# Order of S5 and retention work on VectorE in pass 1 of a hybrid decoder layer

**Trace summary.** One profiled execution on the slowest core, in us unless ns is written; L12 is line 12 of the kernel. 1 busy time (PEld: TensorE's weight loads), 2 busy tenths in 40 slices (PEclk: granted clock), 3 DMA queues, 4 the chain that ended last, 5 costly groups with the idle time before them and its releaser, 6 DMA issues.

```text
span 1189.4 us, 31754 instructions; the slowest of 8 cores (1175.5 to 1189.4 us)
## 1 busy us (share of the span) xinstructions
PE 1036.4 (87%) x12388; PEld 764.2 (64%) x12388; DVE 536.7 (45%) x1032; ACT 399.7 (34%) x880; POOL 259.1 (22%) x266
## 2 busy tenths in 40 slices
PE   0529577788979689999999999899999999999997
PEld 0416244454654578888888886577777777777773
DVE  4514666577687546774544431223333222232222
ACT  1204448745654324444344441122112222211110
POOL 2713533443444323432222220000000000000000
PEclk9959888887998889999999999999999999999999
DMA  9992347964593947334975599512222221122100
GB/s 173 173 173 77 90 92 144 198 138 83 126 190 77 163 114 183 108 115 141 220 189 154 137 178 216 124 46 81 81 83 80 78 66 63 63 69 71 59 28 35
DMA packets 115922, 139.21 MB, mean 117 GB/s; under 512 B 53032, under 2 KB 74152, under 8 KB 115776
## 3 DMA queue, kind: packets, MB, share of 16 engines
q0 software_dynamic: 26608, 45.62, 24.1%
q1 hardware_dynamic: 84272, 84.88, 24.0%
q10 hardware_dynamic: 4896, 6.69, 1.7%
HBM read 144.23 MB, written 38.54 MB: 154 GB/s over the span
## 4 chain that ended last, share of the span: by engine, by line
PE 73%; DVE 8%; DMA 7%; issue 4%; POOL 3%; another core or an unknown queue 2%; SPq 1%; ACT 1%; DVEq 0%; POOLq 0%; ACTq 0%
PE PS L1061 17%; PE PS L1075 17%; PE PS L954 5%; PE PS L914 5%; PE PS L932 5%; DMA arena<-w_down 4%; PE PS L641 3%; PE PS L621 3%; PE PS L980 3%; PE PS L999 2%; DVE arena L1431 2%; DMA arena<-xin 2%; PE PS L651 2%; PE PS L1091 1%
## 5 line engine op out<-in xcount | busy, mean ns | idle before, releaser
L1061 PEld LDWEIGHTS PS<-arena 128*128 128x128 bf16 x4352 | 244.3, 98 | 3.5
L1061 PE MATMUL PS<-arena 128*128 128x128 bf16 x4352 | 245.8, 219 | 0.0
L1075 PE MATMUL PS<-arena 128*128 128x512 bf16 x960 | 209.5, 379 | 0.0
L1075 PEld LDWEIGHTS PS<-arena 128*128 128x128 bf16 x960 | 93.3, 98 | 110.0
L1390 ACT ACTIVATE arena<-PS 128x512 bf16<-128x512 f32 x136 | 77.7, 594 | 125.6 <-PE PS L1061 85.7
L1147 ACT ACTIVATE arena<-PS,arena 128x128 bf16<-128x128 bf16 x256 | 93.1, 481 | 71.0 <-PE PS L595 55.6
L2209 POOL TENSOR_TENSOR arena<-arena 128x1 f32<-128x1 f32 x17 | 9.3, 549 | 477.0 <-DVE arena L1963 465.3
L1929 DVE TENSOR_TENSOR arena<-arena 128x512 bf16<-128x512 bf16 x136 | 56.4, 423 | 113.2 <-ACT arena L1390 112.2
L1956 DVE TENSOR_TENSOR arena<-PS,arena 128x1024 f32<-128x1024 f32 x16 | 19.6, 1224 | 187.4 <-PE PS L1075 171.2
L1398 ACT ACTIVATE arena<-arena 128x1024 bf16<-128x1024 f32 x16 | 16.9, 1057 | 253.0 <-DVE arena L1959 253.0
L641 PE MATMUL PS<-arena 128*128 128x512 bf16 x272 | 67.0, 403 | 22.4 <-DMA arena<-w_in 22.4
(11 more groups left out here) (200 smaller groups left out, 1519.5 us busy)
## 6 DMA issues: line engine op xcount, KB each, us to landing
arena<-xin SPq DMA_DIRECT2D x34, 512.0 KB, 7.1
x1d<-arena SPq DMA_DIRECT2D x17, 512.0 KB, 4.4
arena<-x1d SPq DMA_DIRECT2D x17, 512.0 KB, 4.4
arena<-w_in POOLq DMA_DIRECT2D x4, 2048.0 KB, 28.2
arena<-w_ada POOLq DMA_DIRECT2D x8, 1024.0 KB, 11.6
arena<-w_up POOLq DMA_DIRECT2D x8, 1024.0 KB, 12.5
arena<-w_down POOLq DMA_DIRECT2D x4, 2048.0 KB, 44.7
yout<-arena SPq DMA_DIRECT2D x16, 512.0 KB, 2.9
```

The source lines that it names most:

```text
L1061: ins = e.matmul(bank(2 + i % 4)[:, fi * 128:(fi + 1) * 128], lhsT=wup[k][:, f * 128:(f + 1) * 128], rhs=hT2[T % 2][:, k, :], start=k == 0 ...
L1075: ins = e.matmul(bank(b + hf), lhsT=hid2[T % 2][:, f, :], rhs=wdn(f)[:, hf * 512:(hf + 1) * 512], start=i == 0, stop=i == 31)
```

**Timings so far.**

| what | value |
|---|---|
| time, median of 3 runs | 1188.07 us (1187.91 to 1192.34) |
| the profiled execution | 1190.95 us, span 1189.4 us on its slowest core |
| TensorE busy | 1036.4 us (87% of the span) |
| VectorE busy | 536.7 us (45%) |
| ScalarE busy | 399.7 us (34%) |
| GpSimd busy | 259.1 us (22%) |
| chain that ended last | TensorE 73%, VectorE 8%, DMA 7%, issue 4%, GpSimd 3% |

**Computes.**

```python
h = rms_norm(x, norm1_g) * (1 + sc1) + sh1
q, k, v, g, u, gate_r, gate_s = split(h @ w_in)
q, k = rotary(q), rotary(k) * dk ** -0.5
scores = einsum('bnihd,bnjhd->bnhij', qc, kc) * decay      # chunks of 128 tokens
ret = scores @ v + inter-chunk part from the running state # 4 heads
ret = rms_normalize(ret) * silu(g)
ssm = s5(u, ...)            # diagonal complex state space scan, gelu, gate
merged = sigmoid(gate_r) * (ret @ w_br) + sigmoid(gate_s) * (ssm @ w_bs)
x = x + gt1 * (merged @ w_out)
h2 = rms_norm(x, norm2_g) * (1 + sc2) + sh2
x = x + gt2 * (square(relu(h2 @ w_up)) @ w_down)
y = rms_norm(x, norm_f_g)   # and the new retention and S5 states
```

**Patch.** In the loop over the tiles of pass 1, VectorE's S5 state write-out, input sums, first decode products and the copy of the decode states move from right after the rotation to behind the masked scores of T-1, the gating of T and the normalised rows of T+2. The modulation step `mod_B` stays where it was, and nothing else changes, on this engine or another.

```diff
                 if T == 1:
                     for i in range(4, 8):
                         K_dve(i)
-                if s_ended(T) is not None:
-                    state_S5(s_ended(T))
-                if s_begun(T - 1) is not None:
-                    inputs_S5(s_begun(T - 1))
                 if T in MB_IT:
                     mod_B(MB_IT[T])
-                if T == PD + 2:
-                    decode_S5(True)
-                if T == PD + 4:
-                    e.wait_ge(s_y, 4)
-                    e.tensor_copy(out=SpD, in_=SD).then_inc(e_Sp, 1)
                 if T + 2 < NT:
                     front_ms(T + 2)
...
                 if T == 0:
                     out_weights_im(1)
                     assert steps[0] == N_CL, steps
+                if s_ended(T) is not None:
+                    state_S5(s_ended(T))
+                if s_begun(T - 1) is not None:
+                    inputs_S5(s_begun(T - 1))
+                if T == PD + 2:
+                    decode_S5(True)
+                if T == PD + 4:
+                    e.wait_ge(s_y, 4)
+                    e.tensor_copy(out=SpD, in_=SD).then_inc(e_Sp, 1)
                 if s_begun(T - 1) is not None:
                     scan_S5(s_begun(T - 1))
```

**Estimate beforehand.** In pass 1, tiles 8 to 16, VectorE was taken to run nearly without a gap in S5 tiles while TensorE waits. Input tiles +4 us and state tiles -3 gave about +1 net: 1189.0 us, range 1184.0 to 1195.0.

**Outcome.** The edit hardly moved the run time (+0.45%).

The kernel became slower by 0.45%: 1195.59 us after against 1191.41 us before, medians of 20 runs each. Five of the 20 runs before were in a slower state of the chip (1244.74 us and more, the others at most 1193.39), so the ratio compares only the others, whose median is 1189.92 us, with the 20 after: 1.0045 (95% interval 1.0034 to 1.0056), or about 5.3 us on 1188.07 (4.0 to 6.7). The profiled execution after took 1193.84 us, with a span of 1192.3 us on its slowest core.

The account below looks back on a forecast made before the run.

Parts of the forecast that it names:

- TensorE's waits for the masked scores would shrink without being a gain in themselves: Pass 1, tiles 8 to 16: TensorE's waits of 10.6 and 5.6 us shrink; VectorE gains only if idle time or operations shrink.
- VectorE would stand 2.9 us for the scores in a tile with input sums: Input-sum tiles, read in tile 13: scores not there when rotation ends, so VectorE stands 2.9 us that the sums fill today.
- the moved operations get shorter away from GpSimd: Behind GpSimd's rotation: input sums save 1.1 us, small carry products about 0.9, state write-out about 1.1.
- the input tiles would lose 0.9 us each, 4 us in all: Tiles 8, 10, 13, 15: 2.9 - 1.1 - 0.9 = 0.9 us lost in each, +4 in all.
- the state tiles would give back 3 us: Tile 14's S5 output matmuls start at 356.4, not 356.8; tile 9 gains 1.5, tile 16 about 2, tile 11 loses 1: -3.
- the 2 us of the sum: Tile 16: a gain of about 2 us through earlier masked scores, counted within the state tiles' -3 us.

**Why the prediction was wrong.**

**The main cause.** Ahead of the masked scores, VectorE's S5 work had filled the time in which TensorE was still making the scores. Moved behind them, it left a gap. Over tiles 8 to 15 VectorE's work became 11.2 us shorter on one core, 11.0 of it in the moved operations, which no longer ran beside GpSimd's rotation; but its idle time grew by 14.5 us (37.0 to 51.6 us): 10.2 us more waiting for the scores (the wait ends with the four transposes that TensorE runs right behind them), 3.4 us more for GpSimd's part of the normalised rows. In six of the eight tiles VectorE goes on to the next tile without a wait, before and after, so there a gap that its shorter work does not make good lengthens the tile; in tile 11 TensorE's q and k come late as well. Tiles 8 to 15 got longer by 3.3 us on the median core, 143.0 to 146.3 us; the kernel, which is timed on its slowest core, by 5.3 us. Both halves of the change lengthen these tiles: with the input sums alone moved they took 145.5 us, and the kernel 1.0030 of its time before (1.0019 to 1.0042); with the state write-out alone 145.9 us, and the kernel 1.0025 (0.9998 to 1.0053), which is not clear of no change.

**That TensorE's waits for the masked scores would shrink without being a gain in themselves: right.** They fell from 16.2 to 3.1 us on the slowest cores of the two profiles. But TensorE's waits for VectorE in tiles 8 to 15 did not fall on the whole: on one core the groups over 0.5 us that name VectorE's results add up to 21.2 us before and 24.1 us after, the largest now for the decode sums (6.4 us) and the state write-out (5.0 us).

**That VectorE would stand 2.9 us for the scores in a tile with input sums: right in kind.** It stood 2.34 us in tile 13 and 2.47 us in tile 15, but 1.47 us in tile 8, and in tile 10 not for the scores but 1.51 us for GpSimd. The 2.9 us were read in tile 13 and taken for all four.

**That the moved operations get shorter away from GpSimd: right, and to the size.** Input sums 2.35 to 1.29 us, state write-out 2.34 to 1.27 us, the first carry product 1.01 to 0.17 us. The Trainium skill, on its page "SBUF — State Buffer", section "Who interferes with whom", says that a VectorE instruction with both inputs in SBUF contends with a GpSimd instruction that reads SBUF. The trace agrees: the sums took 2.35 us in a stretch where GpSimd rotated and 1.29 us where it had finished.

**That the input tiles would lose 0.9 us each, 4 us in all: near, and in part by luck.** Tiles 8, 10, 13 and 15 lost 0.7, 0.2, 1.2 and 0.8 us, 2.9 us in all. The sum took a wait of 2.9 us and a saving of 0.9 us on the carry products in each of them. The carry products run in tiles 13 and 15 alone, so in tiles 8 and 10 there was no such saving, and VectorE's idle time grew there by only 1.8 and 1.5 us: two errors that nearly cancel.

**That the state tiles would give back 3 us: this is the step that failed.** It had tile 9 at -1.5, tile 14 at -0.4, tile 16 at -2 and tile 11 at +1. Measured were -1.1 in tile 9, +0.3 in tile 14, and +2.1 in tile 11, of which the next tile gave 1.0 back: +0.3 us in all without tile 16. Three things were missed.

VectorE's wait for the scores, which the sum had in the tiles with input sums only, came in state tiles too: 2.03 us in tile 11 and 1.95 us in tile 14.

```profile
288.89 0.69 DVE L1633 TENSOR_TENSOR arena<-PS,arena 128x512 bf16<-128x512 f32 x1 [2.03 <-PE PS L679]
```

For tile 14 the forecast rests on the one core of the profile where that tile was out of the ordinary (18.5 us against 15.4 on the seven others, granted clock 0.72 against 0.94 on core 0). There the scores and the transposes that follow them ended at 349.4 us, before the rotation did; on core 0 they ended at 341.7 us, 1.3 us after the rotation. The S5 output matmuls, which were to start 0.4 us earlier, started 9.87 us after the tile's first rotation on the slowest core of the profile after; before, they had started after 10.62 us on the odd core and 9.76 us on core 0.

The second is TensorE's clock in tile 11. TensorE waits 1.52 us there for the state write-out, where it did not wait before (it waited 0.97 us for the masked scores), and the q and k matmuls behind the S5 output matmuls are slower. The S5 output, then q and k, on one core after and then before:

```profile
292.76 0.22 PE L810 MATMUL PS<-arena 128*128 128x64 bf16 x2 [1.52 <-DVE arena L1740]
...
296.32 4.70 PE L621 MATMUL PS<-arena 128*128 128x512 bf16 x16
```

```profile
294.93 0.22 PE L810 MATMUL PS<-arena 128*128 128x64 bf16 x2
...
298.22 3.40 PE L621 MATMUL PS<-arena 128*128 128x512 bf16 x15
```

The windows of the whole tile 11 (length, then busy times of PE, PEld, DVE, ACT and POOL, granted clock, DMA share, GB/s), after and then before:

```profile
282.61:299.46 16.85, 15.33 (x179) 10.07 (x178) 8.64 (x27) 9.20 (x25) 5.16 (x5) 0.90 0.22 50
```

```profile
285.37:300.07 14.70, 13.61 (x177) 9.32 (x178) 10.45 (x28) 7.75 (x21) 5.59 (x5) 1.00 0.11 34
```

The granted clock of the tile fell from 1.00 to 0.90 of 2.4 GHz. It was still 1.00 from 292.8 to 295.0 us, right behind the wait, in the S5 output matmuls; from 295.0 to 298.4 us it was 0.51, nearly all at 1.2 GHz:

```profile
295.00:298.40 3.40, 3.40 (x23) 1.86 (x20) 0.90 (x4) 2.69 (x7) 0.00 (x0) 0.51 0.21 33
```

The q and k matmuls took 4.70 us instead of some 3.6 (15 recorded in 3.40 us): about 1 us of the tile's 2.1. The runs with half of the change bear this out. With the state write-out alone moved, TensorE waited the same 1.52 us there and q and k took 5.01 us; with the input sums alone moved it did not wait there and they took 3.62 us:

```profile
299.39 5.01 PE L621 MATMUL PS<-arena 128*128 128x512 bf16 x16
```

```profile
300.17 3.62 PE L621 MATMUL PS<-arena 128*128 128x512 bf16 x16
```

The third is tile 16. Its gain was real (pass 2's first matmuls came 1.3 us sooner after the rotation), but the branch matmuls of pass 2 wait for a load behind it: 10.8 and 14.9 us in the two profiles of the unchanged kernel, 16.1 us after the change (medians of the eight cores). With the write-out of tile 16 alone moved, that gain was 1.8 us, the wait for the load 15.7 us, the branch matmuls began 40.4 us after the rotation, between the 38.4 and 42.5 us of the two profiles of the unchanged kernel, and the kernel took 0.9994 of its time before (0.9985 to 1.0003). None of the 2 us of the sum shows; the interval leaves room for a gain of 1.8 us at most.

**What stays open.** 5.3 us were measured on the slowest core and 3.3 are shown in tiles 8 to 15 of the median core; the other 2 us are not tied to a place. They are not a later start of pass 2 that the profiles can show: from tile 16's rotation to the first branch matmul the unchanged kernel took 38.4 us in one profile and 42.5 in another, the changed one 40.3, and neither issuing the last store of u as early as before nor putting the weight loads behind it moved that start forward (40.7 and 41.4 us). Single cores can lose more: in the profile after, two of the eight needed 3.0 and 6.1 us more than the median for tiles 8 to 15, and the second of them spent 4.3 us of this in tile 13 waiting for the S5 output to be loaded for the gate matmuls. In the three profiles with both halves moved (the change, the change with the sums of tile 15 back in place, the change with the weight loads behind u) 7 of 24 cores lay over 1 us above the median of their profile; in the three with the old order in tiles 8 to 15 (twice the kernel before, once with the write-out of tile 16 moved) it was 2 of 24. Since the slowest core counts, this may be where the rest went, but no run tests it. The interval of the measured difference reaches down to 4.0 us.

**The range** of 1184 to 1195 us was centred on a gain in the state tiles that did not come; the measured ratio on 1188.07 us gives 1193.4 us, inside it, and the median of the 20 runs, 1195.59 us, lies just above it.

**What to carry to other kernels.**

Before an operation is moved behind another on an in-order engine, ask what the engine does while the other's input is still being made: work that fills such a wait costs little where it stands, and is added to the wait when it stands behind it. Here the moved work got 11.0 us shorter and still lost to 14.5 us of new idle time. Read the wait in each tile, and on more than one core, before it goes into a sum for all. Count a gain at the end of a stage only if what the next stage waits for last depends on it. And where the engine that gets an operation later feeds TensorE, price the new gap with the matmuls behind it too, since they can run at the lower clock: behind 1.52 us of new wait, q and k took 4.70 us instead of some 3.6.

**What was not expected of the hardware.**

GpSimd gained from the change too: its last rotation product took 1.04 us after where it took 1.30 us before, beside VectorE's S5 work. And the load that opens pass 2 varies more between two profiles of one kernel (first branch matmul, median of the cores, 38.4 and 42.5 us after the rotation of tile 16) than the whole change costs in pass 1, while the same median of tiles 8 to 15 repeats to a tenth of a microsecond (143.0 us in both).
